# Attention's row maxima 26 steps ahead of the logits in place of 30, a head's row turned 5 steps after its last maximum in place of 8

### What is the reference?

```python
for i in range(S // Q_BLOCK):
    q0 = i * Q_BLOCK
    L = q0 + Q_BLOCK
    s = jnp.einsum('bhqd,bhkd->bhqk', qh[:, :, q0:L], kh[:, :, :L])
    s = s + cum[:, :, q0:L, None] - cum[:, :, None, :L]
    causal = jnp.arange(L)[None, :] <= (q0 + jnp.arange(Q_BLOCK))[:, None]
    p = jax.nn.softmax(jnp.where(causal, s, -jnp.inf), axis=-1)
    outs.append(jnp.einsum('bhqk,bhkd->bhqd', p, vh[:, :, :L]))
```

### What was edited?

Two constants of `attend` and the one worked out from them. At step k the maximum made is that of step k + 26 in place of k + 30; ahead of the first scores stand six steps (-6 to -1) in place of ten. A head's row is turned five steps after its last maximum in place of eight, that is two steps ahead of the head's first scores in place of three; the order of GpSimd's and VectorE's row work against the last maximum is the same (sums one step after it, largest two, pieces three).

```diff
@@ -2056,8 +2056,8 @@
     HALF_AT = sum(t < CB // 2 for t, _ in GRID)
     NQK = H * U
     PV_LAG = 5
-    ROW_LAG, COPY_LAG = 8, 9
-    AHEAD = U + ROW_LAG + 2
+    ROW_LAG, COPY_LAG = 5, 6
+    AHEAD = U + ROW_LAG + 1
     assert U + ROW_LAG < AHEAD + 1 and COPY_LAG + U - 1 - AHEAD < 0
```

### Where does the old version spend its time?

One profiled execution on the slowest core, in us unless ns is written; L12 is line 12 of the kernel. 1 busy time (PEld: TensorE's weight loads), 2 busy tenths in 40 slices (PEclk: granted clock), 3 DMA queues, 4 the chain that ended last, 5 costly groups with the idle time before them and its releaser, 6 DMA issues. The chain is left out here.

```text
span 1501.9 us, 29227 instructions; the slowest of 8 cores (1479.3 to 1501.9 us)
## 1 busy us (share of the span) xinstructions
PE 1381.7 (92%) x11499; PEld 1013.7 (67%) x11499; DVE 987.1 (66%) x1783; ACT 739.3 (49%) x1397; POOL 451.7 (30%) x596
## 2 busy tenths in 40 slices
PE   5787989999999999999997489999999998999987
PEld 5783464845566464846565268889888995888863
DVE  2886565635553555635523789999869968999872
ACT  1432323333333333423213958888768655677741
POOL 1012403123031304113103431232313222789931
PEclk9999999999999999999998559999969998999999
DMA  7971121121213121121112222322111144956101
GB/s 239 304 257 56 57 91 51 51 84 57 99 50 111 52 94 62 46 90 50 43 50 86 66 68 47 82 62 65 46 29 42 22 101 98 207 124 171 58 2 56
DMA packets 106325, 128.73 MB, mean 86 GB/s; under 512 B 49574, under 2 KB 84489, under 8 KB 101545
## 3 DMA queue, kind: packets, MB, share of 16 engines
q1 hardware_dynamic: 105965, 126.79, 28.4%
q0 software_dynamic: 224, 0.08, 0.3%
HBM read 90.83 MB, written 36.00 MB: 84 GB/s over the span
## 5 line engine op out<-in xcount | busy, mean ns | idle before, releaser
L511 PE MATMUL pmm<-hh,wh 128*128 128x512 f16 (+2 forms) x824 | 262.7, 333 | 17.3 <-ACT hh L588 8.3
L511 PE MATMUL pmm<-hl,wh 128*128 128x512 f16 (+2 forms) x824 | 262.7, 333 | 0.0
L511 PE MATMUL pmm<-hh,wl 128*128 128x512 f16 (+2 forms) x824 | 262.5, 332 | 0.0
L700 DVE RECIPROCAL stdb<-stdb 128x512 f32<-128x512 f32 (+1 forms) x48 | 122.5, 2553 | 140.5 <-ACT stdb L638 140.5
L798 POOL CAST stage<-qn 128x512 f16<-128x512 f32 (+1 forms) x48 | 24.1, 503 | 490.4 <-DVE qn L706 490.4
L2285 ACT ACTIVATE p<-psc,kfac,sc 128x512 f32<-128x512 f32 x160 | 124.3, 778 | 48.0 <-PE psc L2375 47.2
L511 PEld LDWEIGHTS pmm<-hh,wh 128*128 128x128 f16 x824 | 81.0, 98 | 91.1 <-ACT hh L588 13.8
L2260 POOL TENSOR_TENSOR plo<-p 128x512 f16<-128x512 f32 x116 | 134.4, 1184 | 21.1 <-ACT p L2285 20.6
L511 PEld LDWEIGHTS pmm<-hl,wh 128*128 128x128 f16 x824 | 80.9, 98 | 74.1 <-issue 12.2
L511 PEld LDWEIGHTS pmm<-hh,wl 128*128 128x128 f16 x824 | 81.1, 98 | 68.4 <-issue 2.5
L2471 DVE TENSOR_REDUCE kfac<-pm 128x1 f32<-128x512 f32 x160 | 104.7, 682 | 15.2 <-PE pm L2334 14.1
(11 more groups left out here) (393 smaller groups left out, 3512.5 us busy)
## 6 DMA issues: line engine op xcount, KB each, us to landing
xt<-in_x SPq DMA_DIRECT2D x32, 512.0 KB, 6.8
wst<-in_w_in SPq DMA_DIRECT2D x8, 1860.0 KB, 19.8
adaw<-in_ada_w SPq DMA_DIRECT2D x8, 1536.0 KB, 15.5
scratch_z<-stage SPq DMA_DIRECT2D x40, 256.0 KB, 2.0
scratch_v<-vst SPq DMA_DIRECT2D x8, 1040.0 KB, 5.5
v<-scratch_v SPq DMA_DIRECT2D x8, 1040.0 KB
scratch_k<-stage SPq DMA_DIRECT2D x32, 256.0 KB, 2.5
zf<-scratch_z SPq DMA_DIRECT2D x16, 256.0 KB, 2.6
```

The source lines that it names most:

```text
L511: mm = nc.tensor.matmul(out, lhs(l, k), rhs(r, k), start=(k == 0 and c == 0), stop=(k == KT - 1 and c == 2))
L700: nc.vector.reciprocal(stdb[:, t], stdb[:, t]).then_inc(qk_rec, 1)
```

### How long did it take before?

| | |
|---|---|
| time, median of 3 | 1501.25 us (1493.95 to 1682.99) |
| profiled execution: its own time | 1503.68 us |
| its span (slowest of 8 cores: 1479.3 to 1501.9) | 1501.9 us |
| PE / DVE / ACT / POOL busy over the span | 92% / 66% / 49% / 30% |
| 1300 to 1340 us: PE, DVE, ACT, POOL busy of 40 | 39.87, 37.80, 30.39, 35.30 |
| 1420 to 1460 us, the same | 33.84, 31.53, 19.49, 17.16 |

### What happened to the run time?

Slower: a run takes 0.66% more time than it did.

| | before | after |
|---|---|---|
| median, all runs (11 each) | 1495.73 us | 1505.00 us |
| ratio of the fast runs | | 1.0066, 95% interval 1.0041 to 1.0091 |
| profiled execution: its span | 1501.9 us | 1501.5 us |
| 1290 to 1400 us: PE busy of 110 | 109.87 | 101.93 |
| a head in the middle of attention | 20.91 us | 22.68 us |

What follows compares the result with a forecast made beforehand. The prediction took TensorE to set attention's pace, busy 39.87 of 40 us, with VectorE and GpSimd close behind. Start -1.8, tail +0.9 and later heads +9 gave +8 us: 1509 us, between 1499 and 1520.

Steps and rivals of the forecast that it cites:

- The start: Before attention's first scores: three reductions instead of six ahead of the copy of head 0's row, row ready in time; gain about 1.8 us.
- The stand: At the turn in every later head: TensorE arrives at 5.7 us, the row takes 7.3 us, so it waits about 1.6 us.
- The 2 us dropped from seven stands: Later heads: about 2 us off +11 us, for heads where VectorE or GpSimd runs earlier or the tail hides the stand.
- The tail's 0.9 us for four more maxima: Steps 130 to 133: four maxima taken from the start run between scores, about 0.22 us of TensorE each, +0.9 us.
- The size of the whole: Whole kernel: -1.8 + 0.9 + 9 = +8 us, 1509 us, slower by 0.5%.
- The copy should not add a second wait: After the turn in later heads: VectorE works off its lag during TensorE's stand, so the copy adds no further wait.
- The rival that ends not slower: New place of last maximum: VectorE follows closer, row ready after six us, turn hardly waits; 1500 us, no separate chance.
- The rival with the falling clock: At the stands: each also drops TensorE's clock for some steps; near 1530 us, no separate chance.

### Why was the prediction right in its mechanism, and where its terms missed?

**The main cause.** The change made the kernel slower by 0.66% (ratio 1.0066, 1.0041 to 1.0091, about 9.9 us) because in each later head TensorE, which sets attention's pace, reaches the turn of the head's row before GpSimd has made the row, and stands there. (The row is the head's maxima, split by GpSimd into fp16 pieces; the turn is TensorE's transpose of it.) The row needs 7.0 us from the start of the last maximum's product; with five steps between them TensorE is there after 5.3 us and stands 1.78 us, and a head takes 22.68 us for 20.91. With the row made by one operation in place of seven (its two finer pieces left out), and the turn still at five steps, the ratio to the kernel before was 0.9991 (0.9965 to 1.0016): the loss was gone. The same cut in the kernel before gave 0.9979 (0.9947 to 1.0012), which is not shown to be a gain. With the turn moved to five steps alone and the maxima left 30 steps ahead, the ratio was 1.0044 (1.0019 to 1.0069), with 1.5 us of waiting per head. With the turn at eight steps and the maxima 29 ahead it was 0.9994 (0.9960 to 1.0027).

Where the time went between the scores, as the mean of the eight cores; step k is the k-th block of scores, 20 to a head:

| stretch | before | after | difference |
|---|---|---|---|
| steps 0 to 30, one turn | 34.4 us | 36.3 us | +1.9 us |
| steps 30 to 130, five turns | 104.8 us | 113.4 us | +8.6 us |
| steps 130 to 135, four maxima more after | 4.04 us | 4.96 us | +0.9 us |
| step 135 to the last, one turn | 30.6 us | 29.7 us | -0.9 us |

**The start, forecast at -1.8 us because three maxima fewer stand before the copy of head 0's row: right, with less room than it said.** From the first product for the maxima to the first scores it took 23.5 us before, on six of the eight cores, and 21.7 us after, on seven. The forecast called head 0's row ready in time. In the profiled core TensorE stood 2.37 us for this row too, and its turn was over at 1256.29, only 0.15 us before VectorE had done the three reductions that the copy follows (1256.44).

**The stand, forecast at 1.6 us per head: right but for 0.15 us.** The forecast set the row's way, 7.3 us from the start of the step with its last maximum, against the 5.7 us after which TensorE is at the turn. In the changed kernel they are 7.46 (1344.08 to 1351.54) and 5.83 us. The sum left out the 0.15 us from the row's end to the turn's start, which makes the stand 1.78 us.

**The 2 us dropped from seven stands, for heads in which VectorE or GpSimd runs earlier or the tail hides it: one reason held, the other did not.** None of the five middle heads was spared: they are 1.72 us longer on average, on each core alike. The tail did hide the seventh stand: at step 139 it is there (3.09 us for 1.00, and ScalarE sits 2.37 us for scores), but from step 135 to the last scores the changed kernel is quicker by 0.9 us on average. Before, TensorE waited there for what GpSimd and ScalarE had not done yet, as these rows of the kernel before show. The changed kernel has none of these four waits: its TensorE comes later, by the maxima in steps 130 to 133 and by the stand. That this is what removes them is argued from the rows.

```profile
1416.34 0.23 PE L2391 MATMUL po<-v,p 128*128 128x129 f16 x1 [0.51 <-POOL plo L2260]
...
1421.25 0.23 PE L2391 MATMUL po<-v,p 128*128 128x129 f16 x1 [0.44 <-POOL plo L2260]
...
1424.23 0.22 PE L2391 MATMUL po<-v,p 128*128 128x129 f16 x1 [0.36 <-ACT oev L2278]
...
1425.59 0.23 PE L2391 MATMUL po<-v,p 128*128 128x129 f16 x1 [0.40 <-POOL plo L2260]
```

**The tail's 0.9 us for four more maxima: right.** Steps 130 to 135 take 0.9 us more, on every one of the eight cores.

**The size of the whole.** Forecast were 8 us, measured 9.9, with an interval of 6.1 to 13.6, so the times alone don't show the forecast to be off. By the table the stands left after the tail's hiding are 1.9 + 8.6 - 0.9 = 9.6 us, where 9 were forecast. In the profiled core the first 30 steps are longer by 2.9 us and not 1.9, with a wait of 2.75 us in front of an output product at 1288.57 for which the trace names no releaser; its cause stays open.

**"The copy should not add a second wait": right for the changed kernel, not in general.** There the length added to a head (1.77 us) is the stand (1.78). But with the row made by one operation, and so in time, TensorE lost 0.2 us ahead of a head's first scores, just behind the copy.

**The rival that ends not slower** (VectorE closer behind TensorE at the new place, a row in six us) did not come: the row took 7.0 us from the product and 7.46 from the step's start. The reverse showed one step further on: with the turn at six steps and the maxima 27 ahead the row took 7.7 us from the product, and the ratio was 1.0064 (1.0028 to 1.0100). Both the forecast and a later reckoning for that kernel, 0.6 us of stand per head where 1.44 was measured, carried the row's latency over to a new place in the head, and it is not fixed.

**The rival with the falling clock** did not come either: the granted clock stayed 1.00 from 1300 to 1340 us in the changed kernel, with stands of 1.8 us in it. The reason that the prediction gave, that the clock had fallen only after longer idle times, does not hold: in the kernel before the granted clock was 0.50 from 1100 to 1120 us, with TensorE busy all through, and the longest wait in the 60 us before it was 1.18 us, shorter than a stand. What made it fall there stays open.

The Trainium skill's page "SBUF — State Buffer", section "Who interferes with whom", states that VectorE and GpSimd share one pair of ports as an exclusive lock: a VectorE instruction with two SBUF inputs and a GpSimd instruction that reads SBUF contend for it, a `tensor_scalar` in a two-port mode and a GpSimd instruction do too, while `tensor_reduce` never contends. The traces agree: in the kernel with six steps the `tensor_scalar` that makes `xraw` took 0.93 us beside a `plo` of GpSimd that had begun 0.14 us before it, and ended 0.04 us after that (1345.83 for 1345.79), and it took 0.24 us in the changed kernel, where only the short `mt` (0.25 us) ran beside it; over the changed kernel all 160 reductions to maxima took 0.67 to 0.69 us, whatever GpSimd did. That the lock itself is the cause no run here isolates.

### What carries over to other kernels?

The distance between a chain of small operations and its consumer, counted in steps of the engine that sets the pace, costs nothing to cut until it is shorter than the chain: before cutting it, measure the chain's latency from its first event to its last (7.0 us here, 1.89 of them in seven small dependent operations) and divide by the step (1.01 us). A saving made once (1.8 us at the start) is weighed against a stand paid in every round (1.8 us in each of six heads; the seventh was paid back by the tail, where TensorE had waited anyway). Do not carry the latency over unchanged to another place in the loop: it went from 7.0 to 7.7 us when the last maximum was made one step earlier in the head.

### What did the runs show of the hardware that was not expected?

A 128x4 operation of GpSimd is shown as 0.20 us long, but in a chain in which each waits for the one before they follow each other every 0.28 us: seven take 1.89 us for 512 numbers each. A small operation of VectorE (`xraw`, 128x32) took 0.24 us where a short GpSimd operation (`mt`, 0.25 us) had begun 0.14 us before it, and 0.93 us where a long one (`plo`, 1.03 us) had: the first in each head of the changed kernel from 1270 us on, the second in each head of the kernel with six steps.
